# The first operand tile behind a closing norm, written by VectorE with GpSimd's help

**Profile.** How to read it: one execution, slowest core, us unless ns; L and a number is a source line. 1 busy time by engine, 2 the same in 40 slices (tenths; PEclk the granted TensorE clock), 3 DMA queues, 4 the chain that set the end, 5 groups by cost and what they waited for, 6 DMA issues and landing times.

```text
span 1905.1 us, 31454 instructions
## 1 busy us (share of the span) xinstructions
PE 1842.2 (97%) x13110; PEld 1728.2 (91%) x13110; DVE 1448.5 (76%) x1728; ACT 973.7 (51%) x1169; POOL 203.4 (11%) x160
## 2 busy tenths in 40 slices
PE   7978999999999999999999999999999999999997
PEld 7958999999999898889999998898889999998887
DVE  6796998578899578757885797759775886579774
ACT  5453765467666455544353455545554445355552
POOL 0020332000233003000500010001000220001000
PEclk9989999999999999999999999999999999999999
DMA  7413555534455545554454435553555345445551
GB/s 287 150 45 120 177 182 197 199 125 166 176 200 179 198 170 184 185 213 161 155 216 178 177 147 194 207 204 133 199 198 216 142 170 203 155 155 199 186 212 67
DMA packets 46789, 334.65 MB, mean 176 GB/s; under 512 B 5185, under 2 KB 5569, under 8 KB 6465
## 3 DMA queue, kind: packets, MB, share of 16 engines
q1 hardware_dynamic: 46512, 332.20, 48.2%
q0 software_dynamic: 144, 0.52, 0.1%
HBM read 331.65 MB, written 1.05 MB: 175 GB/s over the span
## 4 chain that ended last, share of the span: by engine, by line
PE 84%; DVE 9%; ACT 2%; POOL 2%; issue 1%; DMA 1%; SPq 0%; DVEq 0%; ACTq 0%
PE psum L267 25%; PE psum L270 13%; PE psum L251 11%; PE psum L253 11%; PE psum L252 11%; PE psum L291 7%; PE psum L298 3%; DVE w_lo L233 2%; POOL scratch L1636 1%; POOL x_resid L381 1%; PE psum L587 1%; PE psum L585 1%; PE psum L588 1%; POOL scratch L1633 1%; DVE scratch L1670 1%
## 5 line engine op out<-in xcount | busy, mean ns | idle before, releaser
L224 ACT ACTIVATE w_hi<-w_raw 128x2048 fp32r<-128x2048 f32 x313 | 597.6, 1912 | 449.4 <-PE psum L253 185.6
L233 DVE TENSOR_TENSOR w_lo<-w_raw,w_hi 128x2048 fp32r<-128x2048 f32 x313 | 724.6, 2319 | 36.9 <-ACT w_hi L224 36.8
L251 PE MATMUL psum<-x_split,w_hi 128*128 128x256 f32 x1768 | 505.1, 286 | 12.6 <-DVE x_split L413 10.5
L253 PE MATMUL psum<-x_split,w_lo 128*128 128x256 f32 x1768 | 501.2, 283 | 0.0
L252 PE MATMUL psum<-x_split,w_hi 128*128 128x256 f32 x1768 | 501.1, 283 | 0.0
L267 PE MATMUL psum<-x_split,w_hi 128*128 128x512 f32 x1216 | 429.8, 399 | 0.0
L251 PEld LDWEIGHTS psum<-x_split,w_hi 128*128 128x128 f32 x1768 | 340.3, 192 | 15.4 <-issue 14.0
L270 PE MATMUL psum<-x_split,w_lo 128*128 128x256 f32 x1216 | 341.5, 281 | 0.0
L252 PEld LDWEIGHTS psum<-x_split,w_hi 128*128 128x128 f32 x1768 | 340.3, 192 | 0.4
L253 PEld LDWEIGHTS psum<-x_split,w_lo 128*128 128x128 f32 x1768 | 340.2, 192 | 0.0
L267 PE MATMUL psum<-h_split,w_hi 128*128 128x512 f32 x816 | 288.6, 399 | 0.0
(11 more groups left out here) (238 smaller groups left out, 2447.8 us busy)
## 6 DMA issues: line engine op xcount, KB each, us to landing
w_raw<-stream_in SPq DMA_DIRECT2D x313, 1024.0 KB, 4.8
x_resid<-x_in SPq DMA_DIRECT2D x1, 1024.0 KB, 7.0
y_out<-x_resid SPq DMA_DIRECT2D x4, 256.0 KB, 2.5
scratch<-mask_in SPq DMA_DIRECT2D x1, 768.0 KB, 10.9
scratch<-ev_in SPq DMA_DIRECT2D x1, 512.0 KB, 9.5
scratch<-inv_in POOLq DMA_DIRECT2D x1, 512.0 KB, 4.3
params<-par_in SPq DMA_DIRECT2D x1, 247.0 KB, 7.2
matrices<-mat_in SPq DMA_DIRECT2D x1, 192.0 KB, 8.8
```

Source lines behind the costliest of these rows:

```text
L224: act.activation(w_hi[:, n % RING, :], raw[:, n % RAWS, :], ACT.Copy).then_inc(hi_ready, 1)
L233: dve.tensor_tensor(w_lo[:, n % RING, :], raw[:, n % RAWS, :], w_hi[:, n % RING, :].bitcast(F32), ALU.subtract).then_inc(lo_ready, 1)
L251: pe.matmul(dst, w_hi[:, c.slot, b:b + P], src[:, k0 + k, 0, :], start=opens, stop=False)
L253: done = pe.matmul(dst, w_lo[:, c.slot, b:b + P], src[:, k0 + k, 0, :], start=False, stop=last and k == nk - 1 and m == len(tiles_) - 1)
```

**Starting point.**

| What | Before |
|---|---|
| median of 3 runs | 1906.8 us (1906.0 to 1906.86) |
| span of the profiled execution | 1905.1 us |
| TensorE matmul busy | 1842.2 us, 97% |
| VectorE busy | 1448.5 us, 76% |
| ScalarE busy | 973.7 us, 51% |
| GpSimd busy | 203.4 us, 11% |
| mean granted TensorE clock | 0.986 |

**Reference program.**

```python
def rms_norm_2(x, g):
    xf = x.astype(jnp.float32)
    y = xf * lax.rsqrt(jnp.mean(xf * xf, axis=-1, keepdims=True) + EPS)
    return (y * g.astype(jnp.float32)).astype(x.dtype)

for l in range(DEPTH):
    h = swiglu(rms_norm_2(x, ffn1_pre[l]), ffn1_w_gate_up[l], ffn1_w_down[l])
    x = x + 0.5 * rms_norm_2(h, ffn1_post[l])
    h = hybrid_mixer(rms_norm_2(x, mix_pre[l]), ...)
    x = x + rms_norm_2(h, mix_post[l])
    h = swiglu(rms_norm_2(x, ffn2_pre[l]), ffn2_w_gate_up[l], ffn2_w_down[l])
    x = x + 0.5 * rms_norm_2(h, ffn2_post[l])
```

**Modification.** For the first tile alone, GpSimd makes three products ahead of the root: the residual times the next gain, the output times both gains, and the output times the closing gain. After the root VectorE multiplies the first by the root and adds the second, and writes the sum straight into the operand's high part. GpSimd, beside it, multiplies the residual tile by the root and adds the third product. VectorE's low parts and ScalarE's squares wait for that tile.

```diff
+FIRST_X, FIRST_H, FIRST_G, FIRST_ROOT = 32, 33, 34, 35
...
         def squares_act(act, tr, l):
             for g in range(KT // 2):
+                if g == 0:
+                    act.wait_ge(*tr["first"].count(2, l))
...
         def post_act(act, tr, nxt, gain, l, last):
             root_act(act, tr, l)
-            for k in range(KT):
-                act.wait_ge(*tr["x"].count(k + 1, l))
+            for k in range(1, KT):
+                act.wait_ge(*tr["x"].count(k, l))
                 split_hi(act, nxt, gain, k)
...
             dve.wait_ge(*resid)
             dve.wait_ge(*tr["stat"].after("rms", l))
-            for at, ks in enumerate(((0,), (1,), (2, 3), (4, 5), (6, 7))):
+            dve.wait_ge(*tr["parts"].count(2, l))
+            dve.tensor_tensor(S1(FIRST_ROOT), S1(FIRST_X), RMS, ALU.mult).then_inc(*tr["y"].one())
+            dve.wait_ge(*tr["y"].count(1, l))
+            dve.tensor_tensor(xs[:, 0, 0, :], S1(FIRST_ROOT), S1(FIRST_H), ALU.add).then_inc(*nxt["hi"].one())
+            for at, ks in enumerate(((1,), (2, 3), (4, 5), (6, 7)), 1):
...
+            dve.wait_ge(*tr["first"].count(2, l))
             for k in range(KT):
                 split_lo(dve, nxt, ngain, k, next_layer)
...
+        def post_pool(pool, tr, phase, per, gain, ngain, l, resid):
+
+            _, _, _, event = next(iter(groups(phase, per, l)))
+            pool.wait_ge(*resid)
+            pool.wait_ge(*taken(event + (1 if per > 1 else 0)))
+            pool.tensor_scalar(S1(FIRST_X), x[:, 0, :], ngain[:, 0:1], None, ALU.mult).then_inc(*tr["parts"].one())
+            pool.tensor_scalar(S1(FIRST_H), S1(HB), gain[:, 0:1], ngain[:, 0:1], ALU.mult, ALU.mult)\
+                .then_inc(*tr["parts"].one())
+            pool.tensor_scalar(S1(FIRST_G), S1(HB), gain[:, 0:1], None, ALU.mult).then_inc(*tr["parts"].one())
+            pool.wait_ge(*tr["parts"].count(3, l))
+            pool.wait_ge(*tr["stat"].after("rms", l))
+            pool.tensor_tensor(x[:, 0, :], x[:, 0, :], RMS, ALU.mult).then_inc(*tr["first"].one())
+            pool.wait_ge(*tr["first"].count(1, l))
+            pool.tensor_tensor(x[:, 0, :], x[:, 0, :], S1(FIRST_G), ALU.add).then_inc(*tr["first"].one())
...
             for l in range(LAYERS2):
+                post_pool(pool, PN["postA"], "downA", 3, gains2("postA", l), gains2("mpre", l), l,
+                          resid_before("postA", l))
                 residual_pool(pool, PN["postA"], l)
```

More of the change, by code:

```diff
@@ L446, in post_tracks @@
             return dict(stat=Relay(sem(name + "_stat"), ["mean", "rms"]),
-                        y=Signal(sem(name + "_y_ready"), 5 * n), x=Signal(sem(name + "_x_ready"), 8 * n),
+                        y=Signal(sem(name + "_y_ready"), 5 * n), x=Signal(sem(name + "_x_ready"), 7 * n),
+                        parts=Signal(sem(name + "_first_tile_parts"), 3 * n),
+                        first=Signal(sem(name + "_first_tile_done"), 2 * n),
                         sq=Signal(sem(name + "_squared"), 4 * n), acc=Signal(sem(name + "_summed"), 5 * n),
@@ L1812, in _ @@
             for l in range(LAYERS2):
+                post_pool(pool, PN["postA"], "downA", 3, gains2("postA", l), gains2("mpre", l), l,
+                          resid_before("postA", l))
                 residual_pool(pool, PN["postA"], l)
                 pool_means(pool, l)
+                post_pool(pool, PN["postM"], "w_o", 1, gains2("mpost", l), gains2("preB", l), l,
+                          resid_before("postM", l))
                 residual_pool(pool, PN["postM"], l)
                 if l + 1 < LAYERS2:
+                    post_pool(pool, PN["postB"], "downB", 3, gains2("postB", l), gains2("nextA", l), l,
+                              resid_before("postB", l))
                     residual_pool(pool, PN["postB"], l)
```

**Forecast.** The prediction took TensorE, 97% busy, as the bound; five gaps at 0.15 to 0.6 us each gave 0.75 to 3 us, taken as 1.8 us. It forecast 1905.0 us, 1901.0 to 1907.3 us in 8 of 10 cases.

**Outcome.** About level: a run takes 0.24% more time than it did.

The changed kernel took 1911.43 us in the median of 12 runs (1910.44 to 1912.71), the kernel before 1906.91 us: a ratio of 1.0024, with a 95% interval from 1.0016 to 1.0031. It is slower by 4.5 us.

The account below looks back on a forecast made before the run.

Parts of the forecast that it names:

- GpSimd's share is off the path: Behind each closing norm: GpSimd's products are made ahead, and its two residual-tile steps end before VectorE needs them.
- a disturbance by GpSimd as a way to a slower time: GpSimd's operations disturb VectorE or ScalarE on shared tiles by 1 us per norm, about 1911 us; chance of slower 0.06.
- the 1.8 us that it forecast: Gain taken for all five closing norms, from five times 0.15 to 0.6 us, or 0.75 to 3 us.
- TensorE's gap behind the norm is where time is won: Five gaps, 11.2 us together: without rounding copy and handover on the path, TensorE can start about 0.6 us earlier.
- The second tile hardly moves, so 0.6 us shrinks to 0.15 us: Behind each norm at full clock, TensorE finishes the first tile and waits for the second; at half clock 0.6 us stays.
- A shorter gap could avoid a fall of the clock: After the restart: a fall to 0.50 costs over 1.5 us; avoidable once or twice, mostly not.

**Why the prediction was wrong.**

**The main cause.** GpSimd's two operations on the residual tile run beside VectorE's first operations behind each closing norm and hold them up. The rounded write took 0.83 us and the next tile's product 0.95 us, against about 0.42 us each when GpSimd's two operations were left out; that run took 1906.3 us against 1907.0 us before, while the changed kernel takes 1911.4 us. The 0.86 us that VectorE loses at each of five norms reaches the kernel's end, because VectorE's sequence there (residual tiles, eight low parts, sums of squares, and the low part of the third weight chunk) sets when TensorE can go on to its third chunk. Five times 0.86 us is 4.3 us, of 4.5 us measured by the medians; the profiled execution lost more than that behind the first norm, 1.46 us, where the half clock lasted longer.

**GpSimd's share is off the path: wrong, the first step that failed.** The prediction looked only at when GpSimd's results are needed. They are ready in time (in the profile after, at 873.72 us, and needed at 878.99 us, when VectorE starts on the operand's low parts), but the engines do not run freely beside each other. Two GpSimd operations on tiles that nobody else uses, put into the kernel before, stretched VectorE's operations to 0.71 and 0.94 us and made the kernel 3.5 us slower (1910.5 against 1907.0 us). The Trainium skill, page "SBUF — State Buffer", section "Who interferes with whom", states it: "A DVE instruction with two SBUF inputs contends with a GpSimd instruction that reads SBUF". The trace agrees: behind the first norm each VectorE operation that began while GpSimd's ran ended 0.27 to 0.28 us behind GpSimd's, and the one that had begun 0.06 us ahead of GpSimd's kept its 0.43 us. The prediction did name a disturbance by GpSimd as a way to a slower time, at 1 us per norm and about 1911 us, and gave it too little chance, 0.06. The spread of GpSimd's own durations, 1.3 to 3.35 us for one kind of operation, was a hint: in the profile after, a GpSimd product took 4.94 us beside 4.48 us of VectorE's weight low parts, and the next one of that size, with VectorE idle, 0.55 us. The prediction was right in kind, but it blamed shared tiles, which are not needed. That its 1911 us is so close is partly luck: it took off a gain that did not come, and with the 1.8 us that it forecast its sum is 1910.0 us.

**TensorE's gap behind the norm is where time is won: wrong, the second step.** The prediction took the 2.25 us gap as the path. But TensorE's next stop, the third weight chunk, waited for VectorE already in the kernel before: at all five norms it began 2.43 us behind the start of that chunk's low part on VectorE, and TensorE alone, at the same half clock, reached it only about 0.3 us earlier once VectorE's sequence was cut (15.29 us behind the root instead of 15.56 us). With GpSimd's late operations left out the gap shrank to 1.63 us, and the third chunk still started 15.48 us behind the root: but for 0.07 us, the time came back as a wait of up to 1.6 us for its low part. Two spare products on VectorE ahead of that low part, with nothing else changed, cost as much as the whole change (1911.7 us against 1907.0 us), and two sums of squares fewer on VectorE saved 4.9 us.

**The second tile hardly moves, so 0.6 us shrinks to 0.15 us: right in kind, and still too hopeful.** In the kernels with two sums fewer, where the clock stayed full, the one with the earlier start began TensorE's work 0.60 us earlier and was through its first pass 0.06 us earlier.

**A shorter gap could avoid a fall of the clock: worth nothing while VectorE comes last.** With GpSimd's late operations left out, the first norm was passed at a granted clock of 1.00, the 2.4 GHz level, without a fall, and the third chunk began only 0.08 us earlier. The time that a full clock gives back ahead of a wait for VectorE is spent in that wait. Once VectorE had two sums fewer, the clock did matter: without the earlier start the third chunk began 13.96 us behind the root where the clock stayed full and 15.29 us where it fell. In the changed kernel the half clock lasted longer behind the first norm, over 6 us, and there alone it mattered: the matmul for the next mean came 1.46 us later instead of 0.86 us.

**What to carry to other kernels.**

A gap on the busiest engine is worth only what remains at that engine's next wait: follow the waits from the gap to the next stop before pricing it. The chain of waits names only the last, by modelled ends: here it named VectorE behind one norm and TensorE behind four, and the fixed distance of 2.43 us from VectorE's operation to the third chunk showed VectorE last at all five. With two paths that close, the second soon stops what the first gains: cutting VectorE's alone brought the third chunk 1.6 us forward where the clock stayed full, and 0.3 us where it fell. Work given to GpSimd to relieve VectorE should not run beside VectorE operations with two inputs on the path; price such an operation as ending only behind GpSimd's, which cost 0.2 to 0.5 us each here, even when the tiles have nothing in common.

**What the runs showed of the hardware.**

A VectorE operation with two inputs that began during a GpSimd operation ended 0.27 to 0.29 us behind it in twenty of twenty readings, two behind each of the five norms in two kernels with different tiles. The granted clock did not follow the length of the gap alone: with the same 2.25 us gap behind each norm it fell to half behind all five in the profile of the kernel before, but with the two spare VectorE products TensorE's low-part pass began 9.95 to 9.96 us behind the root at three of the five, as it does at full clock, and 11.2 to 11.4 us at the two others. With the gap at 1.63 us, in the changed kernel without GpSimd's late operations, it fell behind two of five norms, and with two sums fewer besides, behind one of five.
